# Queries and keys projected with tokens on the partitions, normed along the row and transposed by DMA

## What was changed

Queries and keys are projected like the values, with tokens on partitions. ScalarE squares the bank (scaled by 1/8, so that the squares sum to the mean), VectorE sums each head's 64 squares along the row, GpSimd takes the power, and VectorE multiplies the bank into QN. SyncE's DMA queue transposes each 128 x 512 tile into QR or KR, and GpSimd multiplies the queries by the two norm gains afterwards. The steps ss and bc on TensorE, the copy to TMP on VectorE and the spreading on GpSimd are gone.

Two more products move to GpSimd: the attention output times its gate (fy, from VectorE, through a new buffer FO), and the squared decay (a2; before, ScalarE took a second exponential). The order strings of all engines are new. TMP has two slots in place of three, and G1 lies in YL.

```diff
# TensorE
-            elif k in ("zq", "zk", "zx", "zl"):
-                ft = {"zx": 0, "zl": 4, "zq": 8, "zk": 12}[k] + i
+            elif k in ("zx", "zl"):
+                ft = {"zx": 0, "zl": 4}[k] + i
...
-            elif k in ("zv", "zg"):
-                c = 4 if k == "zv" else 5
+            elif k in ("zv", "zg", "zq", "zk"):
+                c = {"zv": 4, "zg": 5, "zq": 2, "zk": 3}[k]
                 ht_ready(w, n, i // 2)
...
                 for kt in range(8):
                     o = e.matmul(wb(st)[:, :], HT[:, n % 2, kt, i * 128:(i + 1) * 128], WI[:, kt, c * 512:(c + 1) * 512],
                                  start=(kt == 0), stop=(kt == 7))
-            elif k == "ss":
-                w.wait_ge(a_w, wnum[zof(st)])
-                for u in range(4):
-                    o = e.matmul(wb(st)[:, u * 2:u * 2 + 2], SQ[:, i % 2, u * 128:(u + 1) * 128], IND2, start=True, stop=True)
-                o.then_inc(p_w.sem, p_w.tick(wnum[st]))
-            elif k == "bc":
-                w.wait_ge(g_rs, (n, i))
-                for u in range(4):
-                    o = e.matmul(wb(st)[:, u * 128:(u + 1) * 128], RSXH[:, i % 2, u * 128:(u + 1) * 128], IDENT,
-                                 start=True, stop=True)
...
# TensorE, qk
-                w.wait_ge(d_w, wn("bc", B // 2, hp))
-                w.wait_ge(d_w, wn("bc", B // 2, 4 + hp))
+                w.wait_ge(g_qs, (B // 2, B % 2 * 2 + 1))
+                for u in (b % 2 * 2, b % 2 * 2 + 1):
+                    w.wait_ge(ld_k[u], H // 32 * 4 + b // 2)
...
# ScalarE
-                w.wait_ge(p_w, sq_before[st])
-                e.activation(SQ[:, i % 2, :], wb(st)[:, :], AF.Square).then_inc(a_w.sem, a_w.tick(m))
+                w.wait_ge(d_ss, before(n, i + 4 * (k == "zk"), 2))
+                e.activation(SQ[:, i % 2, :], wb(st)[:, :], AF.Square, scale=0.125).then_inc(a_w.sem, a_w.tick(m))
...
-                w.wait_ge(a_lru, ("aa", n, i))
-                e.activation(L["MM"], L["MM"], AF.Exp, bias=sm(S_HC2 + i), scale=sm(S_HC2 + i)) \
-                    .then_inc(a_lru.sem, a_lru.tick(("a2", n, i)))
...
# VectorE
-            elif k in ("zq", "zk"):
...
-                e.tensor_copy(TMP[:, tslot[st], :], wb(st)[:, :]).then_inc(d_w.sem, d_w.tick(m))
             elif k == "ss":
...
-                e.tensor_scalar(sm(S_SSQS + c, S_SSQS + c + 8), wb(st)[:, 0:8], 1.0 / 64, EPS, ALU.mult, ALU.add) \
-                    .then_inc(d_w.sem, d_w.tick(m))
-            elif k == "bc":
...
-                e.scalar_tensor_tensor(dst, TMP[:, tslot[z], :].rearrange("p (b n) -> p b n", b=2),
-                                       sm(S_QCOL) if i < 4 else sm(S_ONE), wb(st)[:, :].rearrange("p (b n) -> p b n", b=2),
-                                       ALU.mult, ALU.mult).then_inc(d_w.sem, d_w.tick(m))
+                q = sm(S_SSQS + c, S_SSQS + c + 8)
+                e.tensor_reduce(q, SQ[:, i % 2, :].rearrange("p (h d) -> p h d", d=64), AX.X, ALU.add) \
+                    .then_inc(d_ss.sem, d_ss.tick((n, i)))
+                w.wait_ge(d_ss, (n, i))
+                e.tensor_scalar(q, q, EPS, None, ALU.add).then_inc(d_ss.sem, d_ss.tick(("eps", n, i)))
+            elif k == "qn":
...
+                w.wait_ge(g_rsc, (n, i))
+                w.wait_ge(ld_q[i % 4] if i >= 4 else ld_k[i % 4], n - 1 if i >= 4 else n)
+                e.tensor_tensor(QN[:, i % 4, :].rearrange("p (h d) -> p h d", d=64), wb(z)[:, :].rearrange("p (h d) -> p h d", d=64),
+                                bcast(RSC[:, i * 8:i * 8 + 8], [[1, 8], [0, 64]]), ALU.mult).then_inc(d_w.sem, d_w.tick(wnum[z]))
...
# GpSimd
-            elif k == "rx":
...
-                e.tensor_copy(RSXH[:, i % 2, :].rearrange("p (a d) -> p a d", d=64),
-                              bcast(RSC[:, i * 8:i * 8 + 8], [[1, 8], [0, 64]])).then_inc(g_rs.sem, g_rs.tick((n, i)))
+            elif k == "qs":
+                q = QR[:, (2 * n + i // 2) % 4, :, i % 2 * 128:i % 2 * 128 + 128]
+                w.wait_ge(ld_q[i], n)
+                e.tensor_scalar(q, q, sm(S_QCOL), None, ALU.mult).then_inc(g_qs.sem, g_qs.tick((n, i)))
...
+            elif k == "a2":
+                L = LS[i % 2]
+                w.wait_ge(a_lru, ("aa", n, i))
+                e.tensor_tensor(L["MM"], L["AA"], L["AA"], ALU.mult).then_inc(g_a2.sem, g_a2.tick((n, i)))
+            elif k == "fy":
...
+                e.tensor_tensor(Y[:, hp, :, :], FO[:, H % 2, :].rearrange("p (q d) -> p q d", q=2),
+                                GA[:, (B % 2) * 2:(B % 2) * 2 + 2, hp * 128:(hp + 1) * 128], ALU.mult) \
+                    .then_inc(g_y.sem, g_y.tick(H))
...
# SyncE
+            elif k == "qt":
+                u = i % 4
+                w.wait_ge(d_w, wnum[zof(st)])
...
+                e.dma_start_transpose(out=dst, in_=QN[:, u, :]).then_inc(ld.sem, ld.tick(n))
```

More of the change, by code:

```diff
@@ L80 @@
 PE_ORDER = (
[L81 to L90, removed]
@@ L91 @@
-ACT_ORDER = (
[L92 to L97, removed]
@@ L98 @@
-DVE_ORDER = (
[L99 to L105, removed]
+    "bbabbddddcccccccemmmmnfheifjenhegigjncnpggfbbpfhdbmjdibmcccmmnnhmpipjcmnnfdhcmnndfmnjighconogioejgcmmgnonmmeonff"
@@ new lines @@
+    "cnmmhnmommonieednjhccnmmnimnnmjmconmcnfmndncnmmdcnmmndnccnmmgnmmnehfkmminnhjeoonnimmglnfmmnonnjommggnnmmhfnmmenn"
+    "emmncncnmmcnnmmdmmnknjifnmhdlmmjninonccnmmommoncnnmonmmncnmmnfnmmndnnmmhcnmmndnmmnhnkmmjnigmmnnolmmnnojimmnngnmm"
+    "onmennenmmonnmmggnmmnonfmmnonmmnonmnhmmknimnmnenmmnfnmmjnenmmlnhnmmnojnmmnifnmmncnmmngnnmmgnmmnfnmmgnenmmngnmmnc"
+    "nmmnhncmmincnnmmjmnhmmnnfmnfnjmminonmmnonohnmmcmmcnnonidnjcdmmemhcddmnieeoojdcncmmfonfhoccmnddicmnnhgmmnjcmniemn"
+    "jfncnonmmomgdfgnohogcennmmonmmnjhmieneonmmindjncnmmomnoccnmcnnmmdnmmfnccnmmncnmmhmnfnnmijhcmmndnemmnnkfindjonflg"
@@ new lines @@
+    "mmononmmggnnmmghenmmennommnecnnmmdnnkmmjhnmioncmmlncnnmmdmmnnfimmnonnmjcncmmnommnonhfnnmmdnnmmcncnmmcnmnjmmnhnmm"
+    "ngimnenjnmmkidmmnnfolnnmmonnmmeonmnmmnfnmmnonmmnhnmmnmnemmnngnmmjnknimmnmnonmnmhnmmnlinmnmmnnjmmnonmmnonnmmgonmm"
+    "nenmmnmnmnnmnmmnmngnmmnmnnmmnmnnmmnonmmnonmmnnmnmmnmnonnooooo")
+ACT_ORDER = (
+    "aaaaccaccbbbbbbabdmmemgdhjiedgmdfhjifbkffeaaegcimchmbabbmgjmhjibkemmcbgacmeihjfmgbafhjdifbmmafmmdkeebmmgmahjddmc"
+    "imbgbmmhmjimbkbmemmabcmmbmccmbabmmmfmdgehjgimmdahmmlfjemmkimmfmfgmmedmdmmbabmmbmmcmmihemgjclimhjmbbmmkmbmmmmabmm"
+    "emmmmgcbmmcmmgmmihfmmlammhimmjjmfmmdmmdmamffmmkmmmmemgmmhmmjdmmemimdmmlgmmimmahmmjmmbefmmfmmkmmemfmdfmmbmmgabmmh"
+    "bmmmjimmgmeeimmhjmmkmmbgbmamhjcbicmadgbcmchjaddmkcibmbeaegbmbamchcbmmgjfmibmhjmdimbeamkfcfeagmmfbdmmmigmhmjddmhm"
+    "cijbmkmbmbmbmmamecbmbmmbmgmehmmibgmmcdmjehmcijalefmmkmmafmffmdgmdmmmdbmmcmigmhmjbmmbmmlcmmhmemjibmbmmkmmmmgemmcb"
+    "bmmbmmmgmimfmhdimmchmmjjlemmkmmmmmdmemmmmmmgdmmfmmimmmhjmmgmmmmmlhimmjmmkmmmmfdmmmmmmmmfmmmmmmmmmmmmmmmm")
@@ new lines @@
+DVE_ORDER = (
+    "bbccbbcciaddddffgfgfgfgfgbbgifhhkhcghlikrcklrikmjrmjfrtgnojjpddbtbccldnodfpfgfgilbgrtmtmfcrginnopflrbigompcjlfsg"
+    "srbjsickhhmjfhhgjbsckrsnopfeglssekrkbnopflfrggicmfmrgfsignnobfcrgfogfrfgppgbjcklqrlkssbhjihhrmscisnopjejrekmnlok"
+    "frfpgfhggqlrbscffgisgrsfsmgmbnrfongpocpfrigliqjrsblsmcrjshhhkihskbcjrjsmensopslrqknorpkelsrmfbjgjmrcnnojkjipiflg"
+    "frgfogbiplcirmsssnopflfgbgsicmnrfogbpkclfimhgeekkrsbscmfnfgrgobspchsfrfglgnrofprgbjlfrcgikrhmfsbgrsicjnomnjspobp"
+    "sjflkrgselerkkscrmmfhhgssfirifgfgnngborpffcgfglrgohhhpflrmgkqmsrhhbijihcssnnobpjcjojpkreekhsfrklgqsfrgfiglrmsffm"
+    "gsgrsnopnoilfrfigpfgglrjkqsrminsomkrshhnhhsporkljpqrslrssmnkrmnjorpojpssrsrssssss")
@@ L106 @@
 POOL_ORDER = (
-    "aaaaffbcbcbcbcbcbcedabcaddbcaaddbcabcbcdbcabcdbdacdbcabcddabcdbcbcbcdbacbcedbcbcddaadadbcdbcabdcbcbcdbbaccdbcdad"
-    "dadddbcddabcbcdbbccadbcabcdbcdddabcdbadbccbcbdcdbcabcdadbcadbdcbcbcbdcbacdbcbcdbcadadddbcbcdbcdbbccdbcbcbcdddddd"
-    "dddd")
+    "aaaaffbbbbebbbccddaadgdghhbccaagdgbbbhdhgeabdgbahdbagccghbadcbdghcadgbbdhgbgbdabgbdbbcacdhcgadchgdggdbbbgdaghhbb"
+    "dgbdgcbcadbcdacgdgghhadgdghddgbhgdabdbbggadghhbbadccbadhbgdhdgaccbbagdbbgdbdhgagbdhcdcbggagcdbgdahdgchbdbbbdggga"
@@ L110 @@
+    "bbdbcdcbgdhhgaagdccdbgdbbdgghhbbdggcdbbbgcdgdhhcgcdgdgdhdgghdgddggdg")
 SP_ORDER = (
-    "faaaaaccceaebcfabcdabedecccbaccccacddabbeecadebccbadeacdebbcaccdabecccdbacecdecddcceaabbedcaccdbbaceccdcaecfcdeb"
-    "aceccbbabdaecdeadbeccccadbaeccbbdedeccccdeccddcceedccedceccdccedeccdedd")
+    "gaaccccaccafcdcacddcabdgcdcfacbceadddfbceabfcdeabccdedccdafbccbafccdedbdfacdeccafcceddecbfdddcbafcefdddabefbedda"
+    "dfaefddddbbaeccccccabfbadeccdafbageecccfcdcbddcafbcaddebddfecdfbeafcdccefcdaccbcdabefddbddcdecdfecfcccdddcccefed"
@@ L115, in rows @@
+    "fddefefdddddefedddfefee")
 def rows():
@@ L123, in rows @@
     zqk = [("zk" if q >= 4 else "zq", n, q % 4) for n, q in q_]
-    ss, bc = row("ss", q_), row("bc", q_)
+    ss = row("ss", q_)
     sel = [("sel", 0, B) for B in range(16) if B % 8 >= 4]
@@ L129, in rows @@
     tr = row("tr", us[:NPE * 4])
```

(120 more changed lines are left out.)

15 lines of the change are left out of this document (removed).

## What the kernel has to compute

```python
h = rms_norm(x, norm_g) * (1.0 + scale[:, None, :]) + shift[:, None, :]
z = h @ w_in                                  # 1024 -> 3072
xl, gl, q, k, v, ga = jnp.split(z, cuts, axis=-1)        # 512 each
xl = causal_depthwise_conv(xl, conv_w, conv_b)
y_lru = rg_lru(xl, ...) * jax.nn.silu(gl)     # a = exp(log_a), mult = sqrt(1 - a*a), linear recurrence
q = rms_norm(q.reshape(B, S, 8, 64), q_norm_g)           # per token and head of 64
k = rms_norm(k.reshape(B, S, 8, 64), k_norm_g)
y_att = moba_attention(q, k, v).reshape(B, S, 512) * jax.nn.silu(ga)
y = jnp.concatenate([y_lru, y_att], axis=-1) @ w_out
x = x + gate[:, None, :] * y
```

## Baseline

| | us |
|---|---|
| median of three runs | 820.76 |
| profiled execution, its own time | 819.73 |
| its span, slowest core | 818.2 |
| TensorE busy (matmul) | 740.7 |
| ScalarE busy | 578.0 |
| VectorE busy | 532.1 |
| GpSimd busy | 272.4 |

### One profiled run, no edit

How to read it: one execution, slowest core, us unless ns; L and a number is a source line. 1 busy time by engine, 2 the same in 40 slices (tenths; PEclk the granted TensorE clock), 3 DMA queues, 4 the chain that set the end, 5 groups by cost and what they waited for, 6 DMA issues and landing times.

```text
span 818.2 us, 20134 instructions; the slowest of 8 cores (815.3 to 818.2 us)
## 1 busy us (share of the span) xinstructions
PE 740.7 (91%) x6736; PEld 384.7 (47%) x6736; DVE 532.1 (65%) x1156; ACT 578.0 (71%) x765; POOL 272.4 (33%) x256
## 2 busy tenths in 40 slices
PE   0268899999999999999999999999999999999886
PEld 0223344444554555555554545444545555555442
DVE  1035688888777767766456888787778767655244
ACT  2103577778678788888998767667886788889870
POOL 7017224522741245211213645523641245111010
PEclk9999999999999999999999999999999999999999
DMA  8999984252154225332204326352253111122114
GB/s 167 181 198 163 169 135 114 46 152 49 32 162 111 80 58 111 101 80 74 85 2 107 99 78 141 83 151 83 56 137 66 63 38 52 39 82 63 55 56 136
DMA packets 68166, 78.80 MB, mean 96 GB/s; under 512 B 45921, under 2 KB 52193, under 8 KB 68066
## 3 DMA queue, kind: packets, MB, share of 16 engines
q1 hardware_dynamic: 58178, 62.05, 28.0%
q0 software_dynamic: 9888, 15.47, 12.7%
HBM read 65.70 MB, written 16.78 MB: 101 GB/s over the span
## 4 chain that ended last, share of the span: by engine, by line
PE 80%; DMA 5%; ACT 4%; issue 4%; DVE 4%; POOL 2%; DVEq 0%; ACTq 0%; POOLq 0%; SPq 0%
PE W L386 24%; PE W L517 13%; PE W L409 11%; PE OB L504 9%; PE S L477 8%; DMA KV<-w_ada 4%; PE S L483 4%; PE W L428 3%; ACT PT L607 2%; PE W L420 2%; PE W L433 2%; PE W L399 1%; POOL RSC L871 1%; PE W L439 1%; DVE HT L657 1%
## 5 line engine op out<-in xcount | busy, mean ns | idle before, releaser
L607 ACT ACTIVATE PT<-S 128x1024 bf16<-128x1024 f32 x224 | 222.7, 1023 | 31.6 <-PE S L483 20.0
L386 PE MATMUL W<-HT,WI 128*128 128x512 bf16 x1024 | 238.6, 379 | 2.3 <-DVE TMP L672 0.8
L883 POOL TENSOR_TENSOR PT<-PT,CB 128x512 bf16<-128x512 bf16 x64 | 77.9, 1217 | 311.5 <-ACT PT L603 304.2
L871 POOL TENSOR_TENSOR RSC<-SM 128x8 bf16<-128x8 f32 x64 | 113.6, 1776 | 118.8 <-DVE SM L677 118.8
L386 PEld LDWEIGHTS W<-HT,WI 128*128 128x128 bf16 x1024 | 93.9, 98 | 107.4 <-issue 9.2
L504 PEld LDWEIGHTS OB<-KV,PT 128*128 128x128 bf16 x2176 | 91.0, 97 | 60.8 <-issue 34.8
L504 PE MATMUL OB<-KV,PT 128*128 128x65 bf16 x2176 | 108.6, 194 | 8.7 <-ACT PT L607 4.4
L409 PE MATMUL W<-WI,HT 128*128 128x512 bf16 x480 | 113.4, 379 | 0.9 <-DVE SM L677 0.6
L477 PE MATMUL S<-QR,KV 64*128 64x256 bf16 (+1 forms) x1152 | 101.5, 266 | 3.5 <-ACT PT L607 3.2
L517 PE MATMUL W<-WO,YL 128*128 128x512 bf16 x256 | 66.6, 383 | 3.6 <-DMA YA<-Y 2.3
L409 PEld LDWEIGHTS W<-WI,HT 128*128 128x128 bf16 x480 | 43.7, 97 | 49.8 <-issue 4.5
(11 more groups left out here) (111 smaller groups left out, 974.1 us busy)
## 6 DMA issues: line engine op xcount, KB each, us to landing
X<-x SPq DMA_DIRECT2D x63, 512.0 KB, 4.3
out<-X SPq DMA_DIRECT2D x32, 512.0 KB, 3.0
WI<-w_in POOLq DMA_DIRECT2D x5, 1024.0 KB, 61.1
KV<-w_ada POOLq DMA_DIRECT2D x8, 512.0 KB, 25.8
KV<-w_ada POOLq DMA_DIRECT2D x2, 1024.0 KB, 59.3
WO<-w_out POOLq DMA_DIRECT2D x1, 2048.0 KB, 73.4
WI<-w_in POOLq DMA_DIRECT2D x8, 128.0 KB, 37.5
YA<-Y SPq DMA_TRANSPOSE x64, 3.1
```

The costliest lines, as they stand in the source:

```text
L386: o = e.matmul(wb(st)[:, :], WI[:, kt, ft * 128:(ft + 1) * 128], HT[:, n % 2, kt, :], start=(kt == 0), stop=(kt == 7))
L607: e.activation(PT[:, g % 2, :], S[g % 2][:, :], AF.Exp).then_inc(a_ex.sem, a_ex.tick(g))
L871: e.tensor_tensor(RSC[:, c:c + 8], sm(S_SSQS + c, S_SSQS + c + 8), bcast(sm(S_NHALF), [[0, 8]]), ALU.pow).then_inc(g_rsc.sem, g_rsc.tick(( ...
L883: e.tensor_tensor(p, p, bcast(TRI, [[0, 2], [0, 2], [1, 128]]), ALU.mult).then_inc(g_tri.sem, g_tri.tick(H))
```

## Measured

Change in run time: +2.9%.

The changed kernel takes 845.02 us (median of four runs, 843.7 to 910.25) against 821.03 us before. The ratio is 1.0288, with a 95% interval of 1.0268 to 1.0308: it is 24 us slower. One run of each kernel, in which the cores of one die showed a lower clock, is left out of that ratio.

A forecast was written before the change was run, and what follows sets the result against it. The prediction took TensorE to bound the kernel where the change acts. It summed 820.8 - 24 (matmuls) - 8 (waits removed) + 8 (new waits) to about 797 us, and predicted 798 us, range 780 to 822.

The forecast's parts named there:

- 24 us of matmuls: TensorE's sums of squares and spreading of reciprocal roots, 64 groups of four each, leave the chain: 19 to 29 us saved.
- 8 us of waits removed: On TensorE, the waits ahead of the sums of squares and the spreading, 4.7 and 3.2 us, go too.
- 8 us of new waits: Added TensorE waits from the longer hold on a W bank, put at 5 to 10 us and summed as 8.
- TensorE bounds the kernel; what leaves it counts almost in full.: TensorE is busy 740.7 of 818.2 us with 80% of the chain, so work taken from it shortens the time almost fully.
- New waits of 5 to 10 us, transposes included.: On TensorE, mainly the dense projections at the start: the longer bank hold and the transposes add 5 to 10 us.
- A bank is held for 4 to 5 us; two other banks and attention fill that.: Each projection keeps one of three W banks 4 to 5 us; TensorE fills that elsewhere, except in the dense start.
- GpSimd's extra work is off the path.: GpSimd gains about 60 us, VectorE and ScalarE each lose some 26 to 34 us; all counted as nothing.
- The other side: the bank late at every projection, 0.8 us each, 840 us.: GpSimd's fuller queue frees banks late at 64 projections: 51 us against 32 gained, 840 us; chance of slower 0.11.

## Looking back

### Why the prediction was wrong

It forecast 798 us (its sum gives 797), from 24 us of matmuls and 8 us of waits removed against 8 us of new waits, so that TensorE's idle time would stay as it was. The kernel took 845.0 us: TensorE's busy time fell by 17.3 us, and its idle time rose by 39.1 us.

The main cause: the first queries and keys go through DMA transposes at the one time when the weights fill the DMA engines (their queue held 91.8% of the engines' time from 80 to 108 us). There two transposes on the chain took 15.5 and 22.8 us, where one takes 2.5 to 3.3 us later on; TensorE stood for 24.7 us before its first attention scores and for 7.0 us before that for a bank whose product had to wait for a transpose. It lost 27.8 us of busy time between 60 and 120 us and worked on at a granted clock of 0.59 to 0.68. With the six transposes that the first scores need moved to TensorE, and nothing else, the kernel took 830.8 us. The second cause is the bank: a projection's PSUM bank stays taken until its product is written. When the product no longer waited for the power (the norm's factor left out), with no work added, TensorE's waits for banks after 120 us fell from 13.1 to 3.7 us and 845 us became 834.7. With both edits it was 823.4 us, 1.002 of the kernel before.

Point by point:

- *TensorE bounds the kernel; what leaves it counts almost in full.* Right for the size: busy time fell by 17.3 us though part of the rest ran at half clock, and 19 to 29 us had been read from the chain. But it counts only where nothing else ends the wait, and at the start and in the dense stretches something did.
- *New waits of 5 to 10 us, transposes included.* This is the step that failed. The transposes got no price of their own, and there was no look at what else was on the DMA engines when they come first: a DMA share of 1.12 and 1.09 stood in the trace of the kernel before between 60 and 100 us. Not 5 to 10 us came of it but 31.7 us of standing for the transposes (24.7 + 7.0) and, behind it, TensorE at little over half clock; 14.9 us of waits for banks came on top.
- *A bank is held for 4 to 5 us; two other banks and attention fill that.* The hold was sized right: 4.3 us, from Square to product. Its price was not, as the other banks and attention did not fill it: without the 7.0 us that belong to the transposes, TensorE waited 14.9 us for banks, 13.1 us of it after 120 us, mostly where projections are dense.
- *GpSimd's extra work is off the path.* Right for the work that moved there, and better than that: with the two products back on VectorE and ScalarE the kernel took 854.4 us, 9 us more. The sizes were off: GpSimd gained 94 us of busy time and not 60, and VectorE and ScalarE lost 16 and 24 us and not 26 to 34 each.
- *The other side: the bank late at every projection, 0.8 us each, 840 us.* Near in time, only partly so in cause: 14.9 us over 64 projections is 0.23 us each, the products that moved to GpSimd were not the reason, and the larger loss is made once, at the start, by the transposes, on which this path put no price.

TensorE's granted clock was 1.00 from 60 to 120 us before the change. In the changed kernel it was 0.88, 0.59 and 0.68 in the three stretches of 20 us there: it fell to 1.2 GHz for much of the time from 80 to 120 us, in and behind the stall. The Trainium skill, TensorE: Matmul & The Clock Gate, in its first part, has an idle TensorE at the lower of its two clocks; the trace agrees (0.59 from 80 to 100 us). The prediction put no price on it.

What stays open: with both causes reduced the kernel is only level with the one before, although TensorE is busy for 14 us less (726.7 against 740.7). Its idle time is 17 us longer, about half of that between 60 and 120 us and half after. At the start its first scores still come 15 us later than before (93.7 against 78.9 us), with waits of 2.6 us for products into QN, in part the price of the transposes that were moved to TensorE. After 120 us it waits 4.1 us for banks and 8.5 us for exponentials ahead of scores (3.2 us before). No run took these apart, nor the new order of steps on every engine, which came with the change. Copying the bank out at once was meant to test the hold and did not: VectorE paid 56 us for it and the kernel took 874.0 us.
